# Attention of a two-layer trunk: V and ones as the stationary side of the second product, scores issued two pairs ahead, the first half piece of the modulation loaded first

## The chip, the cores and the metric

The program runs on the 8 cores of one Trainium2 chip. All cores run the same instructions on their own data: cores 0 to 3 each take one latent sequence of 1024 tokens, cores 4 to 7 each take four context sequences of 256 tokens. No core talks to another. The metric is the device time of the slowest core in microseconds (us). TensorE (PE) has two levels of its clock, 1.2 and 2.4 GHz; the profile shows the granted clock of a stretch as a share of the higher one. The other engines are VectorE (DVE), ScalarE (ACT), GpSimd (POOL) and SyncE (SP); the last two mostly start transfers here, and POOL's transfers also cast float32 weights to bf16.

## The reference, cut to what matters

Two layers follow each other. Each one normalises and modulates x, projects it, runs three token mixers (A attention, B gated DeltaNet, C gated MLP), and merges them. The part that is changed is attention in mixer A, with 8 heads of width 96 for q and k and 64 for v:

```python
s = jnp.einsum('bqhd,bkhd->bhqk', qi, k).astype(jnp.float32) * scale
pr = jax.nn.softmax(s, axis=-1)
o  = jnp.einsum('bhqk,bkhd->bqhd', pr.astype(v.dtype), v)
...
br = jnp.stack([o_a * jax.nn.silu(z_a), ...], axis=2)
```

The modulation of a layer is `silu(c) @ w_mod[l] + b_mod[l]`: shift, scale and gate. Shift and scale of layer 1 are computed in 8 half pieces of 256 columns.

## The kernel before, in words

**Stages.** Each engine has its own program, written out by hand, with semaphores between them; nothing is reordered by a scheduler. A layer goes through norm, phase A (projections and rotary embedding of q and k, then attention), the z projections of B and C, the convolution, the MLP, DeltaNet and the merge. Attention runs between the last copy of kT (`a_qkT`, L890, on ACT) and the first projection behind it (`silu_zT`, L417, on PE).

**Attention.** Scores are held transposed: 128 keys on the partitions, queries along the free axis. A step ("pair") is one head, one half of the queries (512) and two blocks of 128 keys. `items` lists 80 of them: 4 head pairs, 2 query halves, 2 heads of the pair, 5 pairs of key blocks. Five steps of one head and one query half make a group; there are 16 groups in a layer. For each step:

- `a_S` on PE: two matmuls with 512 columns (L499) put 128x1024 scores into one of two double banks (`SP2`, tiles pp0 and pp1).
- ACT takes the exponential of all 1024 columns (L912) into one of two bf16 buffers `PT`. It waits for the scores, and for the product that read this buffer two steps earlier.
- The second product on PE (L521): eight matmuls with a 128x128 block of `PT` as the stationary side and `vx` as the moving side, 65 columns: V of the head and a column of ones, so that the 65th column of the result is the sum of the softmax. The result has queries on the partitions.

PE issues the scores of step n+1 ahead of the second product of step n. The results of a group add up in one bank of two (`PO`), which DVE sets to zero first (L1202).

At the end of a group DVE takes the reciprocal of the four columns of sums (L1218, 128x4), multiplies, and puts the head's half into `opair`. After the second head of a pair PE turns the four blocks of `opair` round (L528), and DVE multiplies the result into `brT`, which holds silu(z) (L1053, a helper `tt` that all DVE products share).

**The modulation of layer 1** runs inside the attention of layer 0. At steps 8, 17, 26, ... 71 PE does `mod_half` (L387: 16 weight loads and 16 matmuls of one column) with the half piece in `wm`, DVE adds the bias (`mod_piece`), and POOL loads the next half piece (`load_half`, L1664) once PE has done with the one before. `wm` is one buffer.

**POOL's queue** at this place: after its last work in phase A it starts the transfers zb, qkv0 and zc (L1531, weights of the stages behind attention, 1 MB each as bf16) and then the first half piece of `wm`:

```python
load(l, "zb"); load(l, ("qkv", 0))
w.wait_ge(*pe_a.at("kv_end", l)); load(l, "zc")
if l == 0:
    for k in range(8): load_half(1, k, (1, k - 1) if k else None)
```

Of the kernel before, what the change touches and what calls it, by code (L numbers as in the profile page):

```python
# [8 lines left out]
F32 = mybir.dt.float32  # L9
BF16 = mybir.dt.bfloat16  # L10
ALU = mybir.AluOpType
# [74 lines left out]
def emit(tables):  # L86
# [38 lines left out]
    with contextlib.ExitStack() as st:  # L125
# [91 lines left out]
        vx = r.buf([10, 8, 65], BF16)  # L217
# [5 lines left out]
        ckvc = [r.buf([256]) for _ in range(2)]  # L223
# [3 lines left out]
        rt, ru = r.buf([8, 32]), r.buf([8, 32])  # L227
# [5 lines left out]
        kg32 = r.buf([8, 64])  # L233
# [8 lines left out]
        opair = r.buf([4, 128], BF16)  # L242
        rden = r.buf([4])
# [101 lines left out]
        def qk_rows(n):  # L345
            return qnb[n % 3] if n < 8 else ktok[:, n - 8, :]

# [13 lines left out]
        def tensor_program(pe):  # L361
            w = Waiter(pe)
# [130 lines left out]
            def a_S(l, idx):  # L493
# [3 lines left out]
                ps = bank(SP2, ("S", l, idx), act_attn, ("PT", l, idx))  # L497
# [5 lines left out]
            def attention(l):  # L503
# [3 lines left out]
                a_S(l, 0)  # L507
                for idx, (hp, hf, hl, kb) in enumerate(items):
                    h = hp * 2 + hl
                    if kb == 0:  # L510
                        po = bank(PO, ("po", l, idx), dve_attn, ("opair", l, idx + 4))
                        pov = po[:, 0:260].rearrange("p (j e) -> p j e", j=4)
                        w.wait_ge(*dve_attn.at("zero", l, idx))
                    if idx + 1 < len(items):
                        a_S(l, idx + 1)
                    if l == 0 and idx % 9 == 8 and idx // 9 < 8:
                        mod_half(1, idx // 9)
                    w.wait_ge(*act_attn.at("PT", l, idx))
# [1357 lines left out]
```

## Time and profile before

| | us |
|---|---|
| median of 3 runs | 1851.76 |
| lowest and highest run | 1851.67 and 1868.35 |
| the profiled execution's own time | 1852.66 |
| its span on the slowest core (core 0) | 1850.6 |
| attention of layer 0, from its first weight load for scores to the first weight load of `silu_zT` | 190.68 to 307.86 |
| attention of layer 1, the same | 1115.43 to 1214.62 |

The spans of the cores lie between 1822.3 and 1850.6 us. In the rows below, L numbers are lines of the kernel before. PEld is PE's weight load. Tile names leave buffer numbers out: pp is a double bank of scores, ps a single bank, arena the big shared buffer in SBUF (qT, kT, vx, PT, opair and more).

### The profile page before, as it was taken

To read this page: it belongs to the slowest core of one execution; us is meant where nothing else is said; L and a number is where in the kernel's file an instruction comes from. 1 tells how busy PE (TensorE), PEld (TensorE's weight loads), DVE (VectorE), ACT (ScalarE), POOL (GpSimd) and SP (SyncE) were. 2 spreads that over 40 slices of the span, in tenths; PEclk is the share of its full clock that TensorE was granted. 3 is DMA by queue.
4 is the path that set the end of the run, shared out by engine and by line. 5 is a ranking of instruction groups with operands and counts; after the bars stand their busy time and mean duration, and the time that the engine had idled before them with its cause. 6 is when DMAs were issued, how large, how long until landed. Compare 5 with 4: busy or idle time off the path is not lost.

```text
span 1850.6 us, 30990 instructions; the slowest of 8 cores (1822.3 to 1850.6 us)
## 1 busy us (share of the span) xinstructions
PE 1454.8 (79%) x11281; PEld 981.7 (53%) x11348; DVE 853.1 (46%) x1579; ACT 696.7 (38%) x1276; POOL 503.2 (27%) x540
## 2 busy tenths in 40 slices
PE   0765478997799998678876656799958999969887
PEld 0543234573688887333343433346638988864333
DVE  0355122156467677224452551114465677752445
ACT  2455486442333333111133557844422333322110
POOL 0156100242453533100001561003335353520000
PEclk9988699998799999789988888999978999979889
DMA  9800732710000000644107005025100000032343
GB/s 214 108 14 10 91 47 38 104 24 12 1 2 24 24 17 9 102 69 69 23 1 123 15 9 80 2 29 79 23 12 1 24 2 24 24 64 47 62 69 114
DMA packets 92419, 83.60 MB, mean 45 GB/s; under 512 B 8048, under 2 KB 85872, under 8 KB 92272
## 3 DMA queue, kind: packets, MB, share of 16 engines
q0 software_dynamic: 65728, 58.04, 22.1%
q1 hardware_dynamic: 26544, 23.59, 4.3%
q8 instruction: 94, 1.54, 0.3%
q14 instruction: 53, 0.43, 0.1%
HBM read 128.90 MB, written 10.75 MB: 75 GB/s over the span
## 4 chain that ended last, share of the span: by engine, by line
PE 58%; DMA 10%; DVE 10%; ACT 8%; issue 7%; POOL 6%; DVEq 0%; ACTq 0%; POOLq 0%
PE pp L678 8%; PE pp L673 8%; PE pp L759 7%; DMA wr<-w_in 5%; ACT arena L912 4%; PE pp L417 4%; PE pp L754 3%; DVE arena L1053 3%; POOL arena L1553 3%; DMA wr<-w_mod 3%; PE pp L769 3%; PE pp L554 2%; PE pp L499 2%; PE ps L638 2%; PE pp L595 2%
## 5 line engine op out<-in xcount | busy, mean ns | idle before, releaser
L1053 DVE TENSOR_TENSOR arena<-pp,arena 128x512 f32<-128x512 f32 (+2 forms) x141 | 87.2, 628 | 214.6 <-ACT arena L1033 160.8
L759 PE MATMUL pp<-hT,wr 128*128 128x512 bf16 x602 | 152.7, 396 | 31.8 <-DMA wr<-w_in 30.8
L912 ACT ACTIVATE arena<-pp 128x1024 bf16<-128x1024 f32 x160 | 156.9, 1022 | 51.1 <-PE pp L499 50.2
L1053 DVE TENSOR_TENSOR arena<-twoI,pp 128x512 f32<-128x512 f32 x112 | 76.8, 686 | 143.1 <-PE pp L673 122.7
L991 ACT COPY arena<-pp 128x512 f32<-128x512 f32 x80 | 46.9, 586 | 223.0 <-PE pp L678 223.0
L1531 POOL DMA_DIRECT2D wr<-w_in x32 | 28.6, 897 | 374.2 <-PE pp L754 185.3
L759 PEld LDWEIGHTS pp<-hT,wr 128*128 128x128 bf16 x616 | 61.9, 101 | 111.5 <-issue 44.8
L678 PE MATMUL pp<-arena 128*128 128x128 f32 x768 | 108.0, 284 | 10.8 <-DVE arena L1053 7.7
L1053 DVE TENSOR_TENSOR arena<-arena 128x512 bf16<-128x512 f32 (+3 forms) x196 | 104.6, 551 | 23.2 <-POOL arena L1623 8.5
L1033 ACT ACTIVATE arena<-pp 128x512 f32<-128x512 f32 x77 | 46.0, 597 | 179.5 <-PE pp L759 177.8
L521 PEld LDWEIGHTS ps<-arena 128*128 128x128 bf16 x1280 | 53.6, 100 | 107.1 <-issue 103.9
L673 PE MATMUL pp<-arena 128*128 128x128 f32 x768 | 107.4, 283 | 2.1 <-DVE arena L1053 1.8
L499 PE MATMUL pp<-arena 100*128 100x512 bf16 x320 | 103.5, 408 | 2.5 <-ACT arena L890 2.5
L678 PEld LDWEIGHTS pp<-arena 128*128 128x128 f32 x768 | 93.0, 191 | 22.9 <-issue 22.1
L678 PE MATMUL pp<-wr 128*128 128x128 f32 x768 | 101.6, 275 | 0.0
L673 PE MATMUL pp<-wr 128*128 128x128 f32 x768 | 101.6, 275 | 0.1
L673 PEld LDWEIGHTS pp<-arena 128*128 128x128 f32 x768 | 93.5, 192 | 5.7 <-issue 2.9
L521 PE MATMUL ps<-arena 128*128 128x65 bf16 x1280 | 68.0, 198 | 35.6 <-ACT arena L912 31.7
L673 PEld LDWEIGHTS pp<-wr 128*128 128x128 f32 x768 | 93.3, 192 | 0.3 <-issue 0.2
L678 PEld LDWEIGHTS pp<-wr 128*128 128x128 f32 x768 | 93.2, 191 | 0.3 <-issue 0.2
L1053 DVE TENSOR_TENSOR wr<-twoI,pp 128x512 f32<-128x512 f32 x112 | 76.8, 686 | 24.4 <-PE pp L673 16.3
L754 PE MATMUL pp<-brT,wr 128*128 128x512 bf16 x302 | 82.3, 395 | 3.4 <-DVE brT L1061 3.2
(303 smaller groups left out, 2903.7 us busy)
## 6 DMA issues: line engine op xcount, KB each, us to landing
wr<-w_in POOLq DMA_DIRECT2D x28, 1024.0 KB, 13.4
wm<-w_mod POOLq DMA_DIRECT2D x16, 512.0 KB, 5.7
wr<-w_br POOLq DMA_DIRECT2D x6, 1024.0 KB, 11.9
wr<-w_mod POOLq DMA_DIRECT2D x4, 1024.0 KB, 38.4
x<-xin SPq DMA_DIRECT2D x8, 512.0 KB, 17.7
wr<-w_o POOLq DMA_DIRECT2D x4, 1024.0 KB, 12.6
y<-x SPq DMA_DIRECT2D x8, 512.0 KB, 2.6
nckv<-arena SPq DMA_DIRECT2D x16, 128.0 KB, 1.7
```

The costliest lines, as they stand in the source:

```text
L417: i = pe.matmul(out=ps[:], lhsT=wz[:, kc, j * 128:(j + 1) * 128], rhs=hT[:, kc, hf * 512:(hf + 1) * 512], start=(kc == 0), stop=(kc == 7))
L499: x = pe.matmul(out=ps[:, b * 512:(b + 1) * 512], lhsT=kT[0:100, h, (kb + b) * 128:(kb + b + 1) * 128], rhs=qT[0:100, h, hf * 512:(hf + 1) ...
L521: x = pe.matmul(out=pov[:, j, :], lhsT=PT[idx % 2][:, b * 512 + j * 128:b * 512 + (j + 1) * 128], rhs=vx[:, kb + b, h, :], start=False, st ...
L673: x = pe.matmul(out=ps[:, h * 128:(h + 1) * 128], lhsT=P[:, h, :], rhs=N0[d][:, h, :], start=True, stop=True)
L678: x = pe.matmul(out=ps[:, h * 128:(h + 1) * 128], lhsT=N1[d][:, h, :], rhs=P[:, h, :], start=True, stop=True)
L754: x = pe.matmul(out=yb[:], lhsT=wbr[:, kc, oc_ * 128:(oc_ + 1) * 128], rhs=brT[:, n * 4 + kc, hf * 512:(hf + 1) * 512], start=(kc == 0), s ...
L759: x = pe.matmul(out=gl[:], lhsT=wgp[:, kc, (oc_ % 4) * 128:(oc_ % 4 + 1) * 128], rhs=hT[:, kc, hf * 512:(hf + 1) * 512], start=(kc == 0), ...
L769: x = pe.matmul(out=ps[:], lhsT=mT[:, kc, tb * 128:(tb + 1) * 128], rhs=wo[:, kc, :], start=(kc == 0), stop=(kc == 7))
L912: act.activation(out=PT[idx % 2], in_=SP2.tile("S", l, idx)[:], func=AF.Exp, scale=SC).then_inc(*act_attn.up(("PT", l, idx)))
L991: act.copy(out=P, in_=v4(ps)).then_inc(*act_gdn.up(("P", it) + k))
L1053: return dve.tensor_tensor(out=out, in0=in0, in1=in1, op=op)
L1553: pool.tensor_tensor(out=s[:, lo:32], in0=s[:, lo:32], in1=mhalf[:, 0:32 - lo], op=ALU.pow).then_inc(*pool_a.up(("rs", l, n)))
```

## The change

V and the ones move to the stationary side. `vx` becomes 40 groups of three 64-column fields, V of an even head, ones, V of an odd head, so that any head's V and the ones stand next to each other (`v_and_ones`, 128 columns). `PT` is the moving side with 512 columns. The result of a group has V's 64 rows and 64 equal rows of sums on the partitions and the 512 queries along the free axis; it adds up with `start` and `stop`, so the memset goes, and it needs no turning round, so `opair` and the transposes go. DVE's end of a group is now a reciprocal of 64x512, a product with `brT` and a product with the bank.

PE issues the scores of step n+2 behind the wait for the exponential of step n and ahead of the second product of step n. POOL waits for the last copy of kT, in both layers, and in layer 0 starts the first half piece before zb. Some buffers lie elsewhere (`kg32` in `wm`, `ckvc` in `scr2`, `rt` and `rden` in `scr`), and the memset of the ones in `vx` writes 2560 columns in place of 80, early in phase A.

```diff
-        vx = r.buf([10, 8, 65], BF16)
+        vx = r.buf([40, 3, 64], BF16)
+        vx4 = vx.rearrange("p (n g) s d -> p n g s d", n=10)
...
-        kg32 = r.buf([8, 64])
+        kg32 = wm[:].rearrange("p a b -> p (a b)")[:, 0:1024].bitcast(F32).rearrange("p (h d) -> p h d", h=8)
...
-        opair = r.buf([4, 128], BF16)
-        rden = r.buf([4])
+        rden = scr[:, 0:512]
...
+        def v_and_ones(kb, h):
+            return vx[:, kb * 4 + h // 2, h % 2:h % 2 + 2, :].rearrange("p s d -> p (s d)")
...
                 a_S(l, 0)
+                a_S(l, 1)
                 for idx, (hp, hf, hl, kb) in enumerate(items):
                     h = hp * 2 + hl
                     if kb == 0:
-                        po = bank(PO, ("po", l, idx), dve_attn, ("opair", l, idx + 4))
-                        pov = po[:, 0:260].rearrange("p (j e) -> p j e", j=4)
-                        w.wait_ge(*dve_attn.at("zero", l, idx))
-                    if idx + 1 < len(items):
-                        a_S(l, idx + 1)
+                        po = bank(PO, ("po", l, idx), dve_attn, ("brA", l, idx + 4))
+                    w.wait_ge(*exps(idx).at("PT", l, idx))
+                    if idx + 2 < len(items):
+                        a_S(l, idx + 2)
                     if l == 0 and idx % 9 == 8 and idx // 9 < 8:
                         mod_half(1, idx // 9)
-                    w.wait_ge(*act_attn.at("PT", l, idx))
                     for b in range(2):
-                        for j in range(4):
-                            x = pe.matmul(out=pov[:, j, :], lhsT=PT[idx % 2][:, b * 512 + j * 128:b * 512 + (j + 1) * 128],
-                                          rhs=vx[:, kb + b, h, :], start=False, stop=(kb + b == 9), skip_group_check=True)
-                    x.then_inc(*pe_attn.up(("PV", l, idx)))
-                    if kb == 8 and hl == 1:
-                        ps = bank(TRB, ("oT", l, idx), dve_attn, ("brA", l, idx))
-                        w.wait_ge(*dve_attn.at("opair", l, idx))
-                        for j in range(4):
-                            x = pe.transpose(out=ps[:, j * 128:(j + 1) * 128], in_=opair[:, j, :], identity=identb[:])
-                        x.then_inc(*pe_attn.up(("oT", l, idx), ("attn_end", l)))
+                        x = pe.matmul(out=po[:], lhsT=v_and_ones(kb + b, h), rhs=PT[idx % 2][:, b * 512:(b + 1) * 512],
+                                      start=(kb + b == 0), stop=(kb + b == 9))
+                    x.then_inc(*pe_attn.up(("PV", l, idx), ("attn_end", l)))
...
-                dve.memset(ap=vx[:, :, :, 64:65], constant=1.0).then_inc(*dve_a.up(("vx1", l)))
+                dve.memset(ap=vx[:, :, 1, :], constant=1.0).then_inc(*dve_a.up(("vx1", l)))
...
+                    if kb == 8:
+                        po = PO.tile("po", l, idx - 4)
+                        own, ones = slice(hl * 64, hl * 64 + 64), slice(64 - hl * 64, 128 - hl * 64)
+                        br = brT[own, hp, hf * 512:(hf + 1) * 512]
+                        w.wait_ge(*pe_attn.at("PV", l, idx))
+                        w.wait_ge(*act_a.at("z", l, "za", hp, hf))
                         w.wait_ge(*dve_attn.now())
+                        dve.reciprocal(out=rden[own], in_=po[ones]).then_inc(*dve_attn.up())
                         w.wait_ge(*dve_attn.now())
+                        tt(rden[own], rden[own], br, ALU.mult).then_inc(*dve_attn.up())
+                        w.wait_ge(*dve_attn.now())
+                        tt(br, po[own], rden[own], ALU.mult).then_inc(*dve_attn.up(("brA", l, idx)))
...
                 phase_a(l)
+                w.wait_ge(*act_a.at("kT", l, 9))
+                if l == 0:
+                    load_half(1, 0, None)
                 load(l, "zb")
                 load(l, ("qkv", 0))
                 w.wait_ge(*pe_a.at("kv_end", l))
                 load(l, "zc")
                 if l == 0:
-                    for k in range(8):
-                        load_half(1, k, (1, k - 1) if k else None)
+                    for k in range(1, 8):
+                        load_half(1, k, (1, k - 1))
```

PE at the start of attention, before. Rows with L499 are scores, rows with L521 the second product; pp0 and pp1 are the two banks of scores, ps1 the bank of the first group.

```order
L499 MATMUL pp0<-arena 128x512 [waits d_seg,act_a]
L499 MATMUL pp0<-arena 128x512
L499 MATMUL pp1<-arena 128x512 [waits dve_attn]
L499 MATMUL pp1<-arena 128x512
L521 MATMUL ps1<-arena 128x65 [waits act_attn]
L521 MATMUL ps1<-arena 128x65 x7
L499 MATMUL pp0<-arena 128x512 x2
L521 MATMUL ps1<-arena 128x65 [waits act_attn]
```

The same place after the change; L508 are the scores, L528 the second product.

```order
L508 MATMUL pp0<-arena 128x512 [waits d_seg,act_a]
L508 MATMUL pp0<-arena 128x512
L508 MATMUL pp1<-arena 128x512 x2
L508 MATMUL pp0<-arena 128x512 [waits act_attn]
L508 MATMUL pp0<-arena 128x512
L528 MATMUL ps1<-arena 128x512 x2
L508 MATMUL pp1<-arena 128x512 [waits act_attn]
L508 MATMUL pp1<-arena 128x512
L528 MATMUL ps1<-arena 128x512 x2
```

Before, the wait for an exponential stands ahead of the second product and the next scores follow it; now the wait stands ahead of the scores of two steps later, and the second product, two matmuls in place of eight, comes behind these.

DVE at the ends of the first two groups of layer 0, before (psb holds the block that PE turned round, modcol the modulation):

```order
L1218 RECIPROCAL arena<-ps1 128x4 [waits pe_attn]
L1053 TENSOR_TENSOR arena<-ps1,arena 128x4x64 [waits dve_attn]
L1202 MEMSET ps1 128x260 [waits dve_attn]
L1053 TENSOR_TENSOR modcol<-ps0,colpt 128x2 [waits pe_mod,dve_norm]
L1218 RECIPROCAL arena<-ps2 128x4 [waits pe_attn]
L1053 TENSOR_TENSOR arena<-ps2,arena 128x4x64 [waits dve_attn]
L1053 TENSOR_TENSOR brT<-psb,brT 128x512 [waits pe_attn]
```

The same after the change:

```order
L1213 RECIPROCAL scr<-ps1 64x512 [waits act_a,pe_attn]
L1054 TENSOR_TENSOR scr<-scr,brT 64x512 [waits dve_attn]
L1054 TENSOR_TENSOR brT<-ps1,scr 64x512 [waits dve_attn]
L1054 TENSOR_TENSOR modcol<-ps0,colpt 128x2 [waits pe_mod,dve_norm]
L1213 RECIPROCAL scr<-ps2 64x512 [waits pe_attn,dve_attn]
L1054 TENSOR_TENSOR scr<-scr,brT 64x512 [waits dve_attn]
L1054 TENSOR_TENSOR brT<-ps2,scr 64x512 [waits dve_attn]
```

Each group now ends in three instructions with 512 columns, each behind the one before it, and the reciprocal grows from 4 columns to 512.

POOL between phase A and attention in layer 0, before (wr are the weight buffers, wm the half piece):

```order
L1531 DMA wr0<-w_in 128x8x512
L1531 DMA wr1<-w_in 128x8x512
L1531 DMA wr2<-w_in 128x8x512 [waits pe_a]
L1664 DMA wm<-w_mod 128x8x256
L1664 DMA wm<-w_mod 128x8x256 [waits pe_mod] x8
```

The same after the change:

```order
L1653 DMA wm<-w_mod 128x8x256 [waits act_a]
L1520 DMA wr0<-w_in 128x8x512
L1520 DMA wr1<-w_in 128x8x512
L1520 DMA wr2<-w_in 128x8x512 [waits pe_a]
L1653 DMA wm<-w_mod 128x8x256 [waits pe_mod] x8
```

The first half piece stands ahead of the three big transfers and behind a wait for ACT; the second half piece stands where it stood, behind all three.

## Rows read from the trace of the kernel before

**Rows 1.** Windows: start:end length, busy PE PEld DVE ACT POOL (instructions), PEclk, DMA share, GB/s.

```profile
218.74:231.36 12.62, 10.77 (x110) 5.67 (x111) 2.35 (x8) 7.96 (x8) 0.88 (x1) 0.67 0.35 43
1115.43:1124.45 9.02, 7.30 (x45) 2.84 (x46) 0.55 (x2) 6.29 (x6) 0.61 (x1) 0.50 1.23 200
1124.45:1214.62 90.17, 64.70 (x789) 30.98 (x788) 16.55 (x53) 72.75 (x75) 0.00 (x0) 0.99 0.13 21
310.00:330.00 20.00, 19.89 (x92) 9.11 (x93) 4.10 (x2) 8.20 (x13) 0.89 (x1) 1.00 0.33 45
```

**Rows 2.** Timeline, two steps of layer 1: start, duration, engine, line, instruction, [idle before].

```profile
1124.57 1.94 ACT L912 ACTIVATE arena<-pp 128x1024 bf16<-128x1024 f32 x2 [0.27 <-PE pp L499]
1125.71 0.32 PEld L521 LDWEIGHTS ps<-arena 128*128 128x128 bf16 x8 [0.82 <-issue]
1125.98 0.60 PE L499 MATMUL pp<-arena 100*128 100x512 bf16 x2
1126.68 1.94 ACT L912 ACTIVATE arena<-pp 128x1024 bf16<-128x1024 f32 x2 [0.17 <-PE pp L499]
```

**Rows 3.** Groups by line in 1124.45 to 1214.62: busy us, mean ns, idle before.

```profile
L912 ACT ACTIVATE arena<-pp 128x1024 bf16<-128x1024 f32 x75 | 72.8, 1021 | 15.8 <-PE pp L499 15.8
L1053 DVE TENSOR_TENSOR arena<-ps,arena 128x256 bf16<-128x256 f32 x16 | 6.8, 425 | 2.0 <-DVE arena L1218 0.5
```

**Rows 4.** Timeline, attention of layer 1: first weight load, first exponentials, end.

```profile
1115.43 0.14 PEld L499 LDWEIGHTS pp<-arena 100*128 100x128 bf16 x2 [1.43 <-issue]
1117.85 1.94 ACT L912 ACTIVATE arena<-pp 128x1024 bf16<-128x1024 f32 x2
1214.62 0.25 PEld L417 LDWEIGHTS pp<-hT,wr 128*128 128x128 bf16 x2
```

**Rows 5.** Timeline, attention of layer 0: POOL's first issue, first weight load, the stall, end.

```profile
187.66 2.77 POOL L1531 DMA_DIRECT2D wr<-w_in  x3
190.68 0.14 PEld L499 LDWEIGHTS pp<-arena 100*128 100x128 bf16 x2 [1.43 <-issue]
218.78 0.57 PE L387 MATMUL ps<-scb,wm 128*128 128x1 bf16 x16 [14.83 <-DMA wm<-w_mod]
307.86 1.42 PEld L417 LDWEIGHTS pp<-hT,wr 128*128 128x128 bf16 x8
```

**Rows 6.** DMA issues at 187.7, 189.5, 190.4 and 219.9 us: KB, us from issue to landing.

```profile
wr<-w_in POOLq DMA_DIRECT2D x1, 1024.0 KB, 14.7
...
wr<-w_in POOLq DMA_DIRECT2D x1, 1024.0 KB, 26.5
wm<-w_mod POOLq DMA_DIRECT2D x1, 512.0 KB, 28.2
...
wm<-w_mod POOLq DMA_DIRECT2D x1, 512.0 KB, 6.1
```

**Rows 7.** Reciprocals, one line each: ns min/median/max; then DVE groups of the whole span.

```profile
L1218 DVE RECIPROCAL arena<-ps x32: 182/183/184, 200.2 to 1213.5; 128x4 f32<-128x4 f32 x32
L1091 DVE RECIPROCAL stat<-stat x16: 151/156/164, 19.6 to 976.1; 128x1 f32<-128x1 f32 x16
...
L1218 DVE RECIPROCAL arena<-ps 128x4 f32<-128x4 f32 x32 | 5.8, 183 | 129.8 <-PE ps L521 129.7
L1091 DVE RECIPROCAL stat<-stat 128x1 f32<-128x1 f32 x16 | 2.5, 157 | 4.2 <-ACT stat L804 4.2
L1053 DVE TENSOR_TENSOR arena<-arena 128x512 f32<-128x512 f32 x48 | 33.9, 705 | 3.3
L1053 DVE TENSOR_TENSOR x<-x,arena 128x512 f32<-128x512 f32 x32 | 22.2, 692 | 3.3
L1053 DVE TENSOR_TENSOR arena<-pp,arena 128x512 bf16<-128x512 f32 x32 | 22.0, 687 | 53.8 <-POOL arena L1553 53.8
```

**Rows 8.** DVE's memset of a bank (columns as rows 3); DVE's first idle stretch in phase A (as rows 2).

```profile
L1202 DVE MEMSET ps<- 128x260 f32 x32 | 8.8, 275 | 10.9 <-ACT arena L890 5.1 <-DVE brT L1053 2.8 <-DVE arena L1053 2.6
...
88.82 1.01 DVE L1061 SCALAR_TENSOR_TENSOR arena<-pp,arena,rowpt 128x384 bf16<-128x384 f32 x2 [15.13 <-POOL arena L1560]
```

More of the change, by code:

```diff
@@ L222, in emit @@
         kr32 = [r.buf([32]) for _ in range(2)]
-        ckvc = [r.buf([256]) for _ in range(2)]
+        ckvc = [scr2[:, 512 + i * 256:768 + i * 256] for i in range(2)]
         krc = [r.buf([32]) for _ in range(2)]
@@ L226, in emit @@
         krt, kru = r.buf([32]), r.buf([32])
-        rt, ru = r.buf([8, 32]), r.buf([8, 32])
+        rt, ru = scr[:, 768:1024].rearrange("p (h d) -> p h d", h=8), r.buf([8, 32])
         cosq, sinq, cosk, sink = (r.buf([10, 32]) for _ in range(4))
@@ L346, in qk_rows, with exps @@
             return qnb[n % 3] if n < 8 else ktok[:, n - 8, :]
+        def v_and_ones(kb, h):
+            return vx[:, kb * 4 + h // 2, h % 2:h % 2 + 2, :].rearrange("p s d -> p (s d)")
+        def exps(idx):
+            return act_attn
         def v4(ps):
@@ L496, in a_S @@
                 h = hp * 2 + hl
-                ps = bank(SP2, ("S", l, idx), act_attn, ("PT", l, idx))
+                ps = bank(SP2, ("S", l, idx), exps(idx), ("PT", l, idx))
                 for b in range(2):
@@ L853, in a_k @@
                 w.wait_ge(*pe_a.at("v", l, n))
-                act.copy(out=vx[:, blocks[n], :, 0:64], in_=V0.rearrange("p (h d) -> p h d", h=8)).then_inc(*act_a.up(("vx", l, n)))
+                act.copy(out=vx4[:, blocks[n], :, 0:3:2, :], in_=V0.rearrange("p (g s d) -> p g s d", s=2, d=64)).then_inc(*act_a.up(("vx", l, n)))
             def a_cT(l, n):
@@ L1198, in phase_a @@
                 w.wait_ge(*act_a.at("kT", l, 9))
-                def zero(idx):
-                    if idx < len(items):
-                        dve.memset(ap=PO.tile("po", l, idx)[:, 0:260], constant=0.0).then_inc(*dve_attn.up(("zero", l, idx)))
-                w.wait_ge(*dve_attn.now())
-                zero(0)
                 for idx, (hp, hf, hl, kb) in enumerate(items):
@@ L1210, in phase_a @@
                         mod_piece(1, k, 2, MB.tile("modh", 1, k), "mch", 1, k)
-                    po = PO.tile("po", l, idx - kb // 2)
-                    pov = po[:, 0:260].rearrange("p (j e) -> p j e", j=4)
-                    if kb == 0:
+                    if kb == 8:
[4 more added lines that the diff above has]
+                        w.wait_ge(*act_a.at("z", l, "za", hp, hf))
                         w.wait_ge(*dve_attn.now())
-                        zero(idx + 5)
-                    if kb == 8:
-                        w.wait_ge(*pe_attn.at("PV", l, idx))
-                        dve.reciprocal(out=rden, in_=pov[:, :, 64]).then_inc(*dve_attn.up())
+                        dve.reciprocal(out=rden[own], in_=po[ones]).then_inc(*dve_attn.up())
                         w.wait_ge(*dve_attn.now())
-                        if hl == 0 and (hp, hf) != (0, 0):
-                            w.wait_ge(*pe_attn.at("oT", l, idx - 5))
-                        tt(opair[:, :, hl * 64:(hl + 1) * 64], pov[:, :, 0:64], rden.unsqueeze(2).to_broadcast([128, 4, 64]),
-                           ALU.mult).then_inc(*dve_attn.up(("opair", l, idx)))
-                        if hl == 1:
-                            w.wait_ge(*pe_attn.at("oT", l, idx))
-                            br = brT[:, hp, hf * 512:(hf + 1) * 512]
-                            w.wait_ge(*act_a.at("z", l, "za", hp, hf))
-                            tt(br, TRB.tile("oT", l, idx)[:, 0:512], br, ALU.mult).then_inc(*dve_attn.up(("brA", l, idx)))
+                        tt(rden[own], rden[own], br, ALU.mult).then_inc(*dve_attn.up())
+                        w.wait_ge(*dve_attn.now())
+                        tt(br, po[own], rden[own], ALU.mult).then_inc(*dve_attn.up(("brA", l, idx)))
             def b_diag(l, pi):
```

## The prediction, made before the changed kernel was run

> **What bounds the kernel now.** I read the windows first. In layer 1, with the clock at 2.4 GHz (granted 0.99), ACT is busy 72.75 of 90.17 us, PE 64.70 and DVE 16.55 [rows 1]: ACT leads, but waits 15.8 us for PE's scores [rows 3]. The timeline shows the loop behind it. Exponentials come in twos, 2.11 us from one two to the next (1124.57 to 1126.68). The first of a two ends after 1.02 us at 1125.59 [rows 2, 3]; the weight load of the second product begins 0.12 later, the next scores run from 1125.98 to 1126.58, and ACT starts again 0.10 after that [rows 2]. So a step costs half of (one exponential and one pass through PE), 1.055 us. Eighty of them are 84.4 us; the rest of the 99.2 us of layer 1's attention (1115.43 to 1214.62) [rows 4] is the start at 1.2 GHz and the turning round at the end of every second group. Layer 0 takes 117.2 us (190.68 to 307.86), since PE stands still for 14.83 us at step 8 until the half piece lands [rows 5].
>
> **The new loop.** Sizes first: PE's dense stretch has 92 matmuls of 512 columns in 19.89 us, 0.215 us each at 2.4 GHz [rows 1], so 0.43 at 1.2. Two of them take 0.60 in a record [rows 2]: 0.43 and 0.17 until the last column is out. A step now has four, 0.86 us. An exponential waits for the scores and the second product that PE issues after the exponential two before it; from the end of that one it is 0.12 and 0.03 to the first matmul, 0.86, 0.17 and 0.10, in all 1.28, where it was 1.09. Half of 1.02 + 1.28 is **1.15 us a step**, 0.09 more than before. A group of five takes 5.75.
>
> **DVE's end of a group.** This is the term that decides, and the trace does not show it: a reciprocal with 512 columns. The nearest rows are the same instruction: 157 ns with one column, 183 ns with four [rows 7]. Three columns cost 26 ns, 8.67 each; 183 and 508 times 8.67 are 4.59 us. The lower bound is a product that reads a bank with 512 columns, 0.69 us. The upper one takes the shortest of the one and the longest of the other, (184 - 151)/3 = 11 ns a column, 5.77 us [rows 7]. I take 4.59, because it is the same instruction and both its rows scatter less than they differ. The Trainium skill, "VectorE: DVE Perf Modes", First, the fixed hardware budget, says that Reciprocal is an iterated divide with a repeat count of 8; at that page's 0.96 GHz that is an estimate of 8.33 ns a column and 4.41 us, and the sum below would be -0.6 us in place of +3.7. The rows lie on the side of that rule, not of one column per cycle.
>
> Behind it come a product within SBUF, 0.705, and one that reads the bank, 0.687 [rows 7], each after a wait for the one before it: 0.12 after a reciprocal (2.0 us over 16) [rows 3], 0.10 after a product (3.3 over 32) [rows 7]. The service of a group is s = 4.59 + 0.12 + 0.705 + 0.10 + 0.687 + 0.10 = **6.30 us**. That is more than PE's 5.75. There are two banks, so PE's group g+2 waits until DVE has ended group g, and the wait stands ahead of everything else in PE's queue, the scores too. **DVE takes over the loop**, one group in 6.30 us.
>
> **Layer 1.** The first exponential starts 2.42 us after the first weight load [rows 4] and ends at 3.44; 0.15 later PE begins steps of 4 x 0.43 = 1.72, since the clock stays at 1.2 GHz until 9.02 us (granted 0.50) [rows 1]. Three steps end at 8.75, two more of 1.15 at 11.05, with the last column at 11.2: the first group. DVE then serves 14 groups before PE may begin the last one. For that, two exponentials are ready; its five steps cost 2 x 0.86 and 3 x 1.15, 5.2 us. Attention takes 11.2 + 14 s + 5.2 = 104.6 us against 99.2: **+5.4**.
>
> **Layer 0.** The first half piece is now issued when the last copy of kT ends, at 190.7, and lands between 6.1 us later (what one took alone) and 14.7 later (what the first 1 MB in line took) [rows 6], so by 205.4. PE asks for it at 190.68 + 11.2 + 4 x 1.15 = 206.5: no wait. But the second one is issued behind it, at about 207, and stands last in line. Transfers landed in the order of issue: the third 1 MB at 216.0, the half piece 2.6 us later [rows 6]. From POOL's first issue at 187.66 [rows 5] to that were 30.9 us for 3.5 MB. The same 3.5 MB now begin at 190.7 and end at 221.6, and 2.6 us more for the second half piece make 224.2. PE asks for it nine steps after the first, at some 217. **The stall moves from step 8 to step 17** and shrinks from 14.8 to about 7 us. Before, PE then worked at the lower level for 8.3 us (0.67 granted over 12.62 us) [rows 1]; so now until 232.7. The half piece's matmuls take 0.6 [rows 5], the second product 0.86, steps 18 and 19 each 1.72: group 3 is done at 229.5. Two slow steps and three of 1.15 end group 4 at 236.4. From 236.5 DVE serves groups 4 to 13, with five additions of the bias between them (0.3 each: a small instruction of 0.18 and its gap) [rows 7]: 236.5 + 10 s + 1.5 = 301.0, and 5.2 to PE's end at 306.2 against 307.86: **-1.7**.
>
> **The sum** is 24 s - 147.5 = +3.7 us for s of 6.30.
>
> **At nothing.** The memset of 2560 columns takes at most ten times the 0.28 us of 260 columns [rows 8]; DVE stands idle for 15.13 us there [rows 8], and without that cover it costs 2.8 us a layer. The zero memsets and transposes go from engines that then wait for others; their gain is in the step counts above. POOL's three big transfers begin 3 us later and are used behind attention, 85 us on. DVE ends the last two groups some 7.4 us after PE has gone on; PE's z projections come first, over 20 us [rows 1], before anything of the convolution needs DVE. The buffers that move keep their sizes.
>
> **The forecast.** The profiled execution has 1852.66 us, 0.9 above the median of 1851.76; I add to the median: 1851.8 + 3.7 = **1855.5 us**. About 1% (18.5 us) is what a measurement of this kernel tells from no change; this is inside.
>
> **Rivals.**
>
> 1. *The reciprocal costs one column per cycle, as the product does.* Then s is 2.4, and the loop of 1.15 bounds. Layer 1: 11.2 + 15 x 5.75 = 97.5, -1.7. Layer 0: 236.4 + 11 x 5.75 + six half pieces of 0.6 = 303.3, -4.6. About 1845.5. Against it: the step from 157 to 183 ns. Chance 0.10. If beside that the exponentials came back to back (0.92 us, from 1.94 for two [rows 2]), 27 groups would save another 5 x 0.23 each, 31 us: 1814. It needs both and my loop wrong: 0.03.
>
> 2. *The stall is gone altogether*: the second half piece passes the big transfers or lands before 217. Layer 0 is then 201.9 + 14 s + 2.1 + 5.2 = 297.4, -10.5, the sum -5.1, 1846.7. Against it: the landings in order [rows 6]. Chance 0.07.
>
> 3. *Clearly slower: DVE's service is longer yet.* Its place is the end of a group, its price 24 us of time for each us of s. From s = 6.92 on, a reciprocal of 5.2 us or 9.9 ns a column, the kernel is over 1% slower; at the upper bound of 5.77, s is 7.48 and the time 1851.8 + 32 = 1884. For it: no row has more than four columns. Against: the middle of the rows lies lower. Chance 0.07.
>
> The forecast, with the sum of 24 s - 147.5 and s between 5.9 and 6.7, keeps 0.73. The change may also fail to do what it says at the first half piece: by the upper bound it lands 1.1 us ahead of PE's request, so a late landing costs a us or two and is inside the range.
>
> **Range and chances.** s of 5.9 gives -6, 6.7 gives +13; rivals 1 (its first part) and 2 lie at -6 and -5. The landing of the second half piece adds 2 us to either side. That is 1844 to 1867; the rest, rival 3 and the back-to-back case, is left out. Faster by over 1%: only the back-to-back case, 0.03. Slower by over 1%: rival 3, 0.07. Within 1%: 0.90.
>
> **What the profile after would show.** The 64x512 reciprocal's mean: 4.6 us (forecast), 0.7 (rival 1), over 5.2 (rival 3). DVE busy over nine tenths of attention, and PE's wait ahead of the first scores of a group put down to DVE's product into brT; in rival 1 ACT waits for PE and DVE is half idle. PE's wait for wm: none before the first 16 one-column matmuls, some 7 us before the second 16. The second half piece landing at about 224. Attention of layer 1 near 104.6 us, of layer 0 near 115.5. It would be wrong if the steps between the ends of groups are not 1.15 us, or if attention's time moves by other than these terms.

## The result and the profile after the change

The change makes the kernel a little faster: a median of 1841.79 us, where 13 runs of the kernel before taken beside it have 1851.76. In some executions of either kernel the cores of one half of the chip run at a lower clock and take some per cent longer; without those the ratio is 0.9944, with a 95% interval from 0.9929 to 0.996, or 10.4 us less. The forecast of 1855.5 us had the small change with the wrong sign, and the time lies 2.2 us below the range. "Within 1%" held, but not because the mechanism was right: the first two rivals lay within 1% too.

Attention is where the time went. Over the cores of the one profiled execution of each kernel, the medians are:

| median of the 8 cores, us | before | after |
|---|---|---|
| attention of layer 0 | 115.5 | 106.35 |
| attention of layer 1 | 99.1 | 96.3 |
| PE standing still for a half piece of the modulation | 13.7 | 6.95 |

The profiled execution after the change took 1837.5 us, its slowest core (core 4) a span of 1836.0. In the kernel after, L508 are the scores, L528 the second product, L913 the exponentials, L1213 the reciprocal, L1054 DVE's products, L396 the modulation, L1520 and L1653 POOL's transfers.

The windows of core 4 (columns as in [rows 1]) are the start of attention in layer 1, the rest of it, the stretch behind the stall in layer 0, and the dense stretch behind attention:

```profile
1105.80:1115.00 9.20, 7.23 (x17) 2.35 (x19) 0.00 (x0) 5.49 (x6) 3.63 (x4) 0.52 0.91 137
1115.00:1202.10 87.10, 72.76 (x297) 24.13 (x301) 70.53 (x45) 73.49 (x76) 0.00 (x0) 1.00 0.18 28
228.00:234.20 6.20, 5.98 (x21) 2.08 (x19) 1.76 (x2) 3.07 (x3) 0.87 (x1) 0.52 0.67 85
310.00:330.00 20.00, 19.89 (x92) 9.07 (x93) 3.53 (x2) 6.80 (x12) 0.89 (x1) 1.00 0.33 52
```

In layer 1 three engines now stand close together at 70 to 74 of 87.1 us, and none is full. DVE, at 16.55 of 90.17 us before [rows 1], has 70.53. That is 81%, not the nine tenths and more that the forecast needs. The groups by line from 1117 to 1202 us, nearly the same stretch (busy us, mean ns, idle before), say who waits for whom:

```profile
L913 ACT ACTIVATE arena<-pp 128x1024 bf16<-128x1024 f32 x74 | 71.8, 1021 | 13.2 <-PE ps L528 13.2
L1213 DVE RECIPROCAL scr<-ps 64x512 f32<-64x512 f32 x15 | 50.3, 3355 | 25.0 <-PE ps L528 25.0
L508 PE MATMUL pp<-arena 100*128 100x512 bf16 x146 | 43.2, 377 | 12.8 <-ACT arena L913 12.8
```

The second row holds the answer: the reciprocal took 3355 ns, not 4590, and DVE waits 25.0 us for PE ahead of it. ACT waits for PE's second product, and PE for ACT; in these rows nobody waits for DVE. The timeline of DVE (start, duration, engine, line, instruction, [idle before]) shows the start of one group, the next from end to end, and the start of the one behind it:

```profile
1128.60 3.36 DVE L1213 RECIPROCAL scr<-ps 64x512 f32<-64x512 f32 x1 [1.01 <-PE ps L528]
...
1134.10 3.35 DVE L1213 RECIPROCAL scr<-ps 64x512 f32<-64x512 f32 x1 [0.56 <-PE ps L528]
1137.55 0.69 DVE L1054 TENSOR_TENSOR scr<-scr,brT 64x512 f32<-64x512 f32 x1
1138.35 0.69 DVE L1054 TENSOR_TENSOR brT<-ps,scr 64x512 bf16<-64x512 f32 x1
1140.05 3.36 DVE L1213 RECIPROCAL scr<-ps 64x512 f32<-64x512 f32 x1 [1.01 <-PE ps L528]
```

DVE's service ends at 1139.04, 4.94 us after it began; with the 0.1 us to whatever follows, s, the service of a group, is about 5.05. Then it waits 1.01 us for PE. From 1128.60 to 1140.05 are two groups, 5.725 us each, five steps of 1.145. PE's loop is the bound. The timeline of the exponentials in layer 0 has the step itself:

```profile
212.91 1.94 ACT L913 ACTIVATE arena<-pp 128x1024 bf16<-128x1024 f32 x2 [0.35 <-PE ps L528]
...
214.08 0.59 PE L508 MATMUL pp<-arena 100*128 100x512 bf16 x2 [0.35 <-ACT arena L913]
214.51 0.59 PE L528 MATMUL ps<-arena 128*128 128x512 bf16 x2
...
215.20 1.94 ACT L913 ACTIVATE arena<-pp 128x1024 bf16<-128x1024 f32 x2 [0.35 <-PE ps L528]
```

Two exponentials take 2.29 us from one two to the next, 1.145 a step, where [rows 2] have 2.11. ACT stands for 0.35 us in every two, and what it waits for is L528, the second product that has to be done with the buffer of `PT`. The scores are not what it lacks.

Layer 1 gets shorter although its step is longer, and the kernel before shows why. These are two neighbouring rows of its ACT in layer 1 (core 0), and a row of its waits from 1124.45 to 1214.62 (engine, line waited for, us in total, times, longest):

```profile
1128.79 1.94 ACT L912 ACTIVATE arena<-pp 128x1024 bf16<-128x1024 f32 x2 [0.17 <-PE pp L499]
1132.24 1.94 ACT L912 ACTIVATE arena<-pp 128x1024 bf16<-128x1024 f32 x2 [1.52 <-PE pp L499]
...
PE psb L528 <- DVE arena L1053: 7.7, 8, 1.0
```

At the end of every second group PE turned `opair` round, and waited for DVE ahead of that, 7.7 us in the eight times of the layer. The next two exponentials then came after 3.45 us, where others came after 2.11 [rows 2]. That is 1.34 us more, eight times, some 10.7 us, and with the turning round it is gone. Eighty steps that are 0.09 us longer take 7.2 us of it back. What is left, some 3.5 us, is an estimate near the 2.8 measured.

In layer 0, POOL's issues and the stall (timeline, same columns):

```profile
194.84 1.00 POOL L1653 DMA_DIRECT2D wm<-w_mod  x1 [3.42 <-ACT arena L891]
195.84 2.64 POOL L1520 DMA_DIRECT2D wr<-w_in  x3
...
210.61 0.88 POOL L1653 DMA_DIRECT2D wm<-w_mod  x1 [12.13 <-PE ps L396]
...
227.57 0.56 PE L396 MATMUL ps<-scb,wm 128*128 128x1 bf16 x16 [7.41 <-DMA wm<-w_mod]
```

And the DMA row of the second half piece, issued at 210.61 (KB, us from issue to landing):

```profile
wm<-w_mod POOLq DMA_DIRECT2D x1, 512.0 KB, 16.8
```

The 14.83 us ahead of step 8 [rows 5] are gone. PE stands still once, at step 17, for 7.41 us on this core (5.0 to 9.6 on the eight), until the second half piece is there, 16.8 us after its issue behind the three big transfers.

### The profile page after: what moved, and what is told of

It is laid out like the page before. It is cut to its first block, busy times and chain, and to the rows that moved or that the text cites. A ratio compares the mean times of both kernels' runs of the same rounds, so it can differ in the third digit from the quotient of the medians.

```text
span 1836.0 us, 29077 instructions; the slowest of 8 cores (1807.8 to 1836.0 us)
## 1 busy us (share of the span) xinstructions
PE 1473.1 (80%) x10242; PEld 967.8 (53%) x10324; DVE 974.1 (53%) x1563; ACT 696.0 (38%) x1276; POOL 502.3 (27%) x540
## 4 chain that ended last, share of the span: by engine, by line
PE 60%; DVE 10%; DMA 9%; ACT 8%; issue 7%; POOL 5%; DVEq 0%; ACTq 0%; POOLq 0%
PE pp L679 8%; PE pp L674 8%; PE pp L760 7%; DMA wr<-w_in 5%; ACT arena L913 4%; PE pp L426 4%; PE pp L755 3%; DVE arena L1054 3%; POOL arena L1542 3%; PE pp L508 3%; DMA wr<-w_mod 3%; PE pp L770 3%; PE pp L555 3%; PE ps L528 2%; PE ps L760 2%
## 5 line engine op out<-in xcount | busy, mean ns | idle before, releaser
L1054 DVE TENSOR_TENSOR arena<-pp,arena 128x512 f32<-128x512 f32 (+2 forms) x125 | 81.9, 655 | 210.9 <-ACT arena L1034 155.7
L913 ACT ACTIVATE arena<-pp 128x1024 bf16<-128x1024 f32 x160 | 156.6, 1022 | 42.0 <-PE ps L528 42.0
L1054 DVE TENSOR_TENSOR arena<-twoI,pp 128x512 f32<-128x512 f32 x112 | 76.8, 685 | 144.8 <-PE pp L674 124.2
L1213 DVE RECIPROCAL scr<-ps 64x512 f32<-64x512 f32 x32 | 107.4, 3355 | 54.3 <-PE ps L528 54.2
L1520 POOL DMA_DIRECT2D wr<-w_in x32 | 28.4, 892 | 371.7 <-PE pp L755 183.2
L508 PE MATMUL pp<-arena 100*128 100x512 bf16 x320 | 100.5, 398 | 30.0 <-ACT arena L913 27.5
L679 PE MATMUL pp<-arena 128*128 128x128 f32 x768 | 108.1, 284 | 11.3 <-DVE arena L1054 8.1
L674 PE MATMUL pp<-arena 128*128 128x128 f32 x768 | 107.6, 283 | 2.0 <-DVE arena L1054 1.8
L1054 DVE TENSOR_TENSOR arena<-arena 128x512 f32<-128x512 f32 (+3 forms) x176 | 90.1, 530 | 15.7 <-POOL arena L1612 8.5
L528 PE MATMUL ps<-arena 128*128 128x512 bf16 x304 | 95.7, 392 | 3.0 <-ACT arena L913 1.6
L1054 DVE TENSOR_TENSOR wr<-twoI,pp 128x512 f32<-128x512 f32 x112 | 76.8, 685 | 23.8 <-PE pp L674 15.2
L1065 DVE TENSOR_REDUCE arena<-scr 128x8 f32<-128x768 f32 (+2 forms) x68 | 50.7, 745 | 69.0 <-ACT scr L942 52.7
```

What stands on the lines that cost most here:

```text
L508: x = pe.matmul(out=ps[:, b * 512:(b + 1) * 512], lhsT=kT[0:100, h, (kb + b) * 128:(kb + b + 1) * 128], rhs=qT[0:100, h, hf * 512:(hf + 1) ...
L528: x = pe.matmul(out=po[:], lhsT=v_and_ones(kb + b, h), rhs=PT[idx % 2][:, b * 512:(b + 1) * 512], start=(kb + b == 0), stop=(kb + b == 9))
L674: x = pe.matmul(out=ps[:, h * 128:(h + 1) * 128], lhsT=P[:, h, :], rhs=N0[d][:, h, :], start=True, stop=True)
L679: x = pe.matmul(out=ps[:, h * 128:(h + 1) * 128], lhsT=N1[d][:, h, :], rhs=P[:, h, :], start=True, stop=True)
L913: act.activation(out=PT[idx % 2], in_=SP2.tile("S", l, idx)[:], func=AF.Exp, scale=SC).then_inc(*act_attn.up(("PT", l, idx)))
L1054: return dve.tensor_tensor(out=out, in0=in0, in1=in1, op=op)
```

## The experiments

The theory after the result: the loop with its 1.145 us a step bounds attention in both layers, because the reciprocal is shorter than was taken; DVE would take over only from a service of 5.73 us on. The rivals: DVE bounds already; or the gain came all from the transfer; or the order of the scores made it. Attention times below are medians over the 8 cores of the profiled execution, layer 0 and layer 1, and so is the stall, PE's wait for half pieces. A time that is called a single run has no interval.

### The transfer alone: the kernel before with the first half piece loaded first

```diff
                 phase_a(l)
+                if l == 0:
+                    load_half(1, 0, None)
                 load(l, "zb")
...
-                    for k in range(8):
-                        load_half(1, k, (1, k - 1) if k else None)
+                    for k in range(1, 8):
+                        load_half(1, k, (1, k - 1))
```

> The kernel before, with one edit: POOL starts the first half piece of layer 1's modulation ahead of zb, qkv0 and zc. Theory: the change is two gains that add up, the shorter stall in layer 0 and the new second product in both layers. Then this edit alone moves the stall from step 8 to step 17 and shortens it from about 13 to 15 us to 5 to 9 us; attention of layer 0 on core 0 takes 110 to 113 us (before 117.2, after the change 109.5), attention of layer 1 stays at 99.1 us, and the whole is 5 to 7 us faster, ratio 0.996 to 0.998. Rival, all of the gain is the order of the transfers: layer 0 at 109.5 us and ratio 0.9944. Rival, the order gains nothing since the big transfers hold up the second half piece just as long: layer 0 at 117 us and ratio 1.000.

Measured: attention 107.7 and 99.15 us, a stall of 6.0, 1845.04 us, ratio 0.9964 with 0.995 to 0.9977. That is -7.8 us in layer 0 and nothing in layer 1. The half piece accounts for most of the gain. Core 0, where 110 to 113 us were expected, took 107.2.

### The product alone: the change with the loads in the old order

```diff
-                if l == 0:
-                    load_half(1, 0, None)
                 load(l, "zb")
...
-                    for k in range(1, 8):
-                        load_half(1, k, (1, k - 1))
+                    for k in range(8):
+                        load_half(1, k, (1, k - 1) if k else None)
```

> The changed kernel with POOL's transfers in the order of before: zb, qkv0 and zc ahead of the first half piece, all behind the last copy of kT. Theory: the new second product alone gains 2.9 us a layer, the stall is back at step 8 with 15 to 18 us (it begins 3 us later and PE arrives no later): layer 0 at 114 to 117 us, layer 1 at 96.3, the whole 0 to 6 us faster than before, ratio 0.997 to 1.000. Rival, the gain of the new product is tied to the order of the transfers: layer 1 at 96.3 but layer 0 over 118 us. Rival, the product gains nothing in layer 0: 117 to 120 us.

Measured: attention 114.1 and 96.3 us, a stall of 14.2, 1846.89 us, ratio 0.9979 with 0.9967 to 0.9992. Layer 1 is where the whole change has it, 2.8 us under before; layer 0 gains 1.4, with the stall about as long as before, and shorter than the 15 to 18 expected. So the gain is not the transfer's alone. In attention of layer 0 the two parts add up, 7.8 and 1.4 to the 9.15 of the whole. In time they are worth 0.36% and 0.21%, 6.7 and 3.9 us, each known to some 2.4 us: together 10.6, by which the 10.4 of the whole is accounted for.

### Is DVE the bound? A copy in the place of the reciprocal

The 64x512 reciprocal is left out and a copy stands there. In the spare time of two groups of layer 1 stand reciprocals of other sizes, 1 to 256 columns.

```diff
+  if l and idx // 5 in (2, 3):
...
+      dve.reciprocal(out=o_, in_=i_).then_inc(*dve_attn.up())
-  dve.reciprocal(out=rden[own], in_=po[ones]).then_inc(*dve_attn.up())
+  dve.tensor_copy(out=rden[own], in_=po[ones]).then_inc(*dve_attn.up())
```

> The changed kernel with a copy of the 64x512 sums in place of their reciprocal, so the softmax is not divided rightly; in groups 2 and 3 of layer 1 DVE also takes small reciprocals (1, 4 and 64 columns of a bank, 4 columns 65 apart, 4 columns of SBUF, 256 columns of a bank) to see what a column costs. Theory: DVE's service of 5.07 us is below the loop's 5.73 us a group, so DVE bounds nothing and the copy changes nothing: layer 1 at 96.3 us within 0.5, layer 0 as after the change. Rival, DVE still holds the loop up at the ends of groups: layer 1 drops by 2 us or more. The small reciprocals: if a column costs 6.3 ns throughout (3355 less 157 over 511), 256 columns take 1.75 us, 64 take 0.55 us and 4 dense columns 0.18 us; if the first four columns cost 8.7 each as forecast, the 64 lie at 0.7 us.

Measured: attention 108.4 and 96.65 us, 1842.89 us in a single run. Half of DVE's service is gone, and attention is no shorter; layer 0 is 2 us longer, and its stall is 8.55 us in place of 6.95. DVE is not the bound. The groups by form around the small reciprocals (1132 to 1142 us; busy us, mean ns, idle before):

```profile
L1221 DVE RECIPROCAL scr<-ps 64x256 f32<-64x256 f32 x1 | 1.8, 1750 | 0.1
L1221 DVE RECIPROCAL scr<-ps 64x64 f32<-64x64 f32 x2 | 1.1, 550 | 0.2
L1221 DVE RECIPROCAL scr<-ps 64x4 f32<-64x4 f32 x4 | 0.7, 175 | 0.4
L1221 DVE RECIPROCAL scr<-scr 64x4 f32<-64x4 f32 x2 | 0.3, 170 | 0.2
L1221 DVE RECIPROCAL scr<-ps 64x1 f32<-64x1 f32 x2 | 0.3, 159 | 5.2 <-PE ps L528 5.2
```

From 1 to 64, 256 and 512 columns are 159, 550, 1750 and 3355 ns: (3355 - 159)/511 = 6.25 ns a column, and the points between lie on that line (6.21 to 64, 6.24 to 256). From 1 to 4 columns it is (175 - 159)/3 = 5.3 from the bank, two of the four with columns side by side and two with columns 65 apart; in SBUF the four columns take 170. The slope that I read, 8.67 from 157 ns in SBUF and 183 in the bank, came from rows that differ in more than their columns. Of their 26 ns, 16 are columns by these rows, 2 lie between the one column in SBUF (157) and in the bank (159), and 8 between the 175 here, on 64 partitions, and the 183 before, on 128; where those 8 come from is not shown.

### The order of the scores: the change with the scores one pair ahead

```diff
-                a_S(l, 1)
...
-                    w.wait_ge(*exps(idx).at("PT", l, idx))
-                    if idx + 2 < len(items):
-                        a_S(l, idx + 2)
+                    if idx + 1 < len(items):
+                        a_S(l, idx + 1)
                     if l == 0 and idx % 9 == 8 and idx // 9 < 8:
                         mod_half(1, idx // 9)
+                    w.wait_ge(*exps(idx).at("PT", l, idx))
```

> The changed kernel with the scores issued one pair ahead as before: scores of step n+1, then the wait for the exponential of step n, then the second product. Theory: PE's pass between two exponentials holds the same four matmuls in either order, so a step stays at 1.145 us and layer 1 at 96.3 us within 1. Rival, issuing two pairs ahead is what gains: a step at 1.2 us or more, layer 1 at 100 us or more. Rival, it costs: layer 1 at 94 us or less.

Measured: attention 107.25 and 96.2 us, 1838.37 us in a single run. The order alone is worth nothing that can be seen: layer 1 is the same, and layer 0 has a stall of 8.35 us. The timeline of the exponentials tells why:

```profile
1130.03 2.06 ACT L912 ACTIVATE arena<-pp 128x1024 bf16<-128x1024 f32 x2 [0.23 <-PE pp L508]
1132.32 2.06 ACT L912 ACTIVATE arena<-pp 128x1024 bf16<-128x1024 f32 x2 [0.23 <-PE pp L508]
```

The same 2.29 us for two. ACT now waits for the scores (L508), which stand behind the second product in PE's queue; in the change it waits for the second product (L528), which stands behind the scores. Either way an exponential starts once both are through, since with two buffers it needs both.

### Where DVE takes over: one more reciprocal of 192 columns in each group

```diff
   dve.reciprocal(out=rden[own], in_=po[ones]).then_inc(*dve_attn.up())
+  w.wait_ge(*dve_attn.now())
+  dve.reciprocal(out=scr[own, 512:704], in_=po[ones, 0:192]).then_inc(*dve_attn.up())
```

> The changed kernel with a second reciprocal of 64x192 columns, whose result nothing reads, at the end of every group. By 6.26 ns a column it costs 1.35 us and a gap of 0.10, so DVE's service rises from 5.07 to 6.52 us, above the loop's 5.73. Theory, the prediction's step from a long service to the time was right and only the reciprocal's size was wrong: DVE takes over, layer 1 is 11.2 + 14 x 6.52 + 5.2 = 107.7 us (96.3 without it), groups 6.5 us apart, and DVE busy almost throughout. Rival, the two banks and the waits leave more slack or less than that: layer 1 at 97 to 103 us, or over 112 us (every group's service then adds to the loop, 96.3 + 16 x 1.45 = 119).

Measured: attention 114.15 and 107.6 us, 1860.57 us in a single run, where 7 runs of the kernel before have 1853.57. Groups by line in layer 1 (1117 to 1200 us):

```profile
L1213 DVE RECIPROCAL scr<-ps 64x512 f32<-64x512 f32 x12 | 40.3, 3355 | 14.9 <-PE ps L528 13.7
L508 PE MATMUL pp<-arena 100*128 100x512 bf16 x125 | 39.0, 393 | 20.4 <-ACT arena L913 12.7 <-DVE brT L1054 7.7
L1215 DVE RECIPROCAL scr<-ps 64x192 f32<-64x192 f32 x11 | 14.9, 1355 | 1.1
```

PE now waits for DVE's product into `brT`, the sign that the prediction named. With s = 5.05 + 1.355 + 0.11 = 6.52, the prediction's own sum for layer 1 is 11.2 + 14 x 6.52 + 5.2 = 107.7. For layer 1 the step from a long service to the time was right; the service was not that long. For layer 0 the same sum gives 236.5 + 10 x 6.52 + 1.5 + 5.2 - 190.68 = 117.7 us, 3.5 more than measured; some of what makes layer 0 shorter than its sum is told below.

### A third buffer for the exponentials

```diff
-        PT = [r.buf([1024], BF16) for i in range(2)]
+        PT = [r.buf([1024], BF16) for i in range(3)]
...
-                    if idx >= 2:
-                        w.wait_ge(*pe_attn.at("PV", l, idx - 2))
+                    if idx >= 3:
+                        w.wait_ge(*pe_attn.at("PV", l, idx - 3))
```

> The changed kernel with three buffers for the exponentials in place of two, so that an exponential waits for the second product of three steps earlier. Theory: the loop of 1.145 us holds an exponential back until both the scores and the second product of the step before the last are done; with the third buffer only the scores remain, 0.12 + 0.03 + 0.43 + 0.17 + 0.10 = 0.85 us of PE behind an exponential of 1.02, a step of 0.94 us or a group of 4.7. DVE's service of 5.07 us then bounds: layer 1 at 10.9 + 14 x 5.07 + 4.5 = 86 to 88 us, layer 0 at 97 to 100. Rival, scores alone hold the loop and the buffer does not matter: layer 1 at 95 to 96.5. Rival, PE itself is the bound: layer 1 at 91 to 94.

Measured: attention 99.35 and 86.15 us, 1823.24 us for the profiled execution. One buffer more than in the change is worth 10 us in layer 1, and 7 in layer 0, where the stall has grown to 9.4. The waits of layer 1 (1110 to 1190 us; engine, line waited for, us in total, times, longest), and behind them two reciprocals on the timeline:

```profile
ACT arena L913 <- PE pp L508: 7.0, 17, 0.7
PE pp L508 <- DVE brT L1054: 4.4, 13, 0.7
```

```profile
1124.74 3.36 DVE L1213 RECIPROCAL scr<-ps 64x512 f32<-64x512 f32 x1
1129.78 3.35 DVE L1213 RECIPROCAL scr<-ps 64x512 f32<-64x512 f32 x1
```

The wait for `PT` is gone, and a group takes 5.04 us: s, back to back. Now DVE is the bound, as the forecast had it, at a group of 5.05 in place of 6.30.

### The transfers spread: each big transfer behind a half piece

```diff
                 if l == 0:
                     load_half(1, 0, None)
+                    for k, name in ((1, "zb"), (2, ("qkv", 0)), (3, "zc")):
+                        load_half(1, k, (1, k - 1))
+                        load(l, name)
+                    for k in range(4, 8):
+                        load_half(1, k, (1, k - 1))
...
-                w.wait_ge(*pe_a.at("kv_end", l))
```

> The changed kernel with the three big transfers of layer 0 spread: half piece 1 goes out as soon as PE has done with half piece 0, then zb; half piece 2, then qkv0; half piece 3, then zc. Theory: the stall at step 17 is only the second half piece standing behind 3 MB; with the big transfers behind it, each with 10 us of its own, no half piece is late. Layer 0 loses the stall of 5 to 9.6 us and the slow steps behind it: 97 to 100 us (106.4 as the median of the cores after the change), layer 1 unchanged at 96.3. Rival, the stall moves on to step 26 or 35, behind zb or qkv0: layer 0 at 103 us or more.

Measured: attention 98.35 and 96.3 us, and a stall of 0.1. PE's wait is gone, and layer 0 is 8.0 us shorter than in the change. The single run's 1858.87 us says nothing of the whole: on its two longest cores, 2 and 3, the granted clock was below that of the others outside attention too (0.909 and 0.915 over the span, to 0.922 and more). Cores 4 to 7 end at 1830.6 us at the latest, where they ended at 1836.0 in the change.

### Both: three buffers and the transfers spread

The edits of the last two kernels together, on top of the change.

> The changed kernel with both: three buffers for the exponentials and the three big transfers spread. Theory: the two gains add up, since one is the stall and the other the loop: layer 0 at 88 to 92 us (DVE's 5.07 us a group and eight additions of the bias), layer 1 at 86 to 88, in all 25 to 29 us under the change and 35 to 39 under the kernel before, ratio 0.979 to 0.982. Rival, with shorter groups the half pieces come too late again (a load of 6.5 us and a step of nine groups' steps at 9 us leave little): layer 0 at 95 us or more.

Measured: attention 91.35 and 86.3 us, a stall of 2.6, 1817.42 us, ratio 0.9783, with a wide interval from 0.9686 to 0.988, behind which stand three runs of this kernel. The same kernel in more runs:

> The kernel of e8_spread_three_buffers again in more rounds, for its interval. Theory: attention takes 24 us less than before in layer 0 and 13 us less in layer 1, 37 of 1851.8 us less what the work behind it gives back: a ratio of 0.979 to 0.983. Rival: much of the gain is given back behind attention, where transfers or another clock wait: 0.986 or more.

Measured: attention 91.3 and 86.15 us, 1817.56 us over 5 runs, ratio 0.9813 with 0.9797 to 0.983. Attention is 37.2 us shorter than before, the time 34.6: little is given back. This beats both kernels. With faster steps PE asks for the half pieces sooner, so a stall of 2.6 us comes back, in one to three places, which the kernel with the transfers alone did not have.

### Both, with a copy in the place of the reciprocal

Again the reciprocal is left out and a copy of 512 columns stands there.

> Three buffers, the transfers spread, and a 64x512 copy in the place of the reciprocal (the reciprocal is left out). Theory: with three buffers the bound is DVE's service of a group, 5.06 us (the reciprocal of 3.355 us in it); without the reciprocal it is below 2.5 us, so the exponentials come back to back, about 0.95 us from one to the next in place of 1.145, and layer 1's attention takes 96.3 - 80 x 0.195 = 81 (79 to 83) us, layer 0's 84 to 88; PE waits for DVE nowhere. Rival: with three buffers PE or the scores' own chain bounds, not DVE: layer 1 stays at 86 and layer 0 at 91, as with the reciprocal.

Measured: attention 89.35 and 79.9 us, 1806.21 us in a single run. Layer 1 is as expected, 6 us shorter than with the reciprocal; layer 0 is 1.35 us above the expectation, and PE stands still for 4.15 us. The timeline of ACT in layer 1:

```profile
1129.21 7.51 ACT L913 ACTIVATE arena<-pp 128x1024 bf16<-128x1024 f32 x8
```

Eight exponentials without a gap, 0.94 us each. That is what back-to-back exponentials give: with a third buffer and this order DVE's reciprocal is what stood between.

### Both, with the scores one pair ahead

Three buffers and the spread transfers, and in PE's loop the edit that puts the scores one pair ahead.

> Three buffers, the transfers spread, but the scores issued one pair ahead as before. Theory: with one pair ahead the next scores stand behind the second product, so an exponential still waits for both, 1.28 us after the exponential two before it, whatever the number of buffers: 1.145 us a step, layer 1's attention 96 to 97 us, layer 0's 97 to 101. Rival: the third buffer alone gives the gain and the order is worth nothing: layer 1 86 to 87, layer 0 91 to 93.

Measured: attention 97.4 and 96.1 us, 1831.72 us in a single run. ACT's row in layer 1 (1100 to 1165 us):

```profile
L912 ACT ACTIVATE arena<-pp 128x1024 bf16<-128x1024 f32 x54 | 52.6, 1022 | 11.3 <-PE pp L508 11.3
```

It waits for the scores again, 11.3 us, and the step is back at 1.145. The third buffer without the new order is worth as little as the new order without the third buffer; the two together are worth 10 us in layer 1 and 6 in layer 0 (97.4 to 91.35).

## Why the prediction was wrong, point by point

- **The reciprocal, the term of the sum that failed.** "8.67 each ... 4.59 us" was mis-sized: 3.355 us, 6.25 ns a column. So s is 5.05 and not 6.30, under the loop's 5.73, and "DVE takes over the loop" does not happen. The two rows [rows 7] were of the same instruction, but one with SBUF as its source and one with a bank; their difference of 26 ns was read as columns alone. Of the points measured afterwards, the bank's own 1 and 4 columns differ by 16 ns. Between a slope over three columns and a decision at 512, such an error is multiplied by 170.
- **The Trainium skill's rule.** "VectorE: DVE Perf Modes", First, the fixed hardware budget, gives the repeat count of 8 that seemed to bear the 8.67 out; that it means 8 cycles a column was the prediction's reading. At that page's 0.96 GHz, 6.25 ns are by estimate 6 cycles; the measurement decides, and it does not agree with that reading. So the nearness of 8.33 and 8.67 bore nothing out.
- **The turning point was not priced.** The forecast lay 0.55 us from the point at which PE's loop bounds (s below 5.75, a reciprocal below 4.04 us). Between that point and rival 1's 0.7 us for a reciprocal stood no case, though the loop gives one time for all of them. Rival 1 was in effect "anything under 4.04 us", and 0.10 was too little for that.
- **The loop.** 1.15 us a step was right: 1.145. So were its causes, four matmuls of 512 columns in the pass. The change makes the step longer than before by 0.09 us, and the third buffer shows that the loop was the bound: with it layer 1 fell by 10 us.
- **Layer 1 in rival 1's regime.** 97.5 us against 96.3 to 96.4. Its start was about the 11.2 us worked out (1105.80 to the first reciprocal at 1117.15 is 11.35; in layer 0, 194.39 to 205.65 is 11.26). Five steps of 1.145 in place of 1.15 are 0.4 over 15 groups, and the first weight load behind attention starts some 0.5 us before the last product's last column is out.
- **Layer 0.** The first half piece comes in time: no wait. PE asks for the second one 25.8 us after attention's start (26.3 worked out), it is there 33.2 after (33.5), and the stall is 7.4 us on core 4 (some 7). Where rival 1 gave 112.6 us in all, core 4 took 107.9. The parts: 1.2 us less up to the end of group 4, for the most part since the lower clock behind the stall held for some 6.2 us and not 8.3; 3.0 in the 11 groups after it, 63.9 us against 66.9, as the loop's 63.0 leave 0.15 us for each of the six half pieces and not 0.6; and 0.55 at the end. That the half pieces' matmuls lie in PE's own wait for ACT, 0.35 us in every two steps, would explain the 0.15; no run takes them out to show it.
- **At nothing.** The memset and the three big transfers cost nothing that can be seen. The memset took 2.19 us in each layer on core 4, where 2.8 was the bound, and no engine's wait is put down to it. Behind the attention of layer 0, up to 420 us, PE waits for no weight buffer on cores 0 and 4.
- **The range** ended at 1844: the -6 us of s = 5.9 and of rival 1, less the 2 us put on the landing. With the 4.7 us of layer 0 and the 1.1 of layer 1 above taken off, rival 1's time becomes 1839.7; measured were 1841.8, and the 2.1 us between are not accounted for. Its back-to-back case counts 27 groups where its own two sums have 15 and 11; with 26 it is 1815.6 and not 1814.

What stays open: the profiled executions differ by 15.2 us, 1852.66 to 1837.5, where the medians of the runs differ by 10. The profiled execution after the change is the fastest of its 13 runs, 4.3 us under their median, and the one before lies 0.9 above its own; that is the difference. Within the profiles, part of it is the stretch between the two attentions, in which nothing was changed: 807.5 us on core 0 before and 803.5 on core 4 after. No run here says what varies there. The 12 us by which the two attentions are shorter are enough for the 10.4 of the runs.

## What to carry to other kernels

A cost per column that decides a case must come from rows that differ in columns only, and over more than three of them; where it has to be stretched 100 times, name the value at which the bound changes and give each side of it its own time and chance. In a loop of two engines count what the next step needs from both: issuing the scores sooner paid nothing while two buffers made an exponential wait for the second product, and a third buffer paid nothing with the old order, but both together took 10 us off an attention of 96. And a transfer that stalls an engine should go ahead of the ones whose results are used 85 us later, for every piece and not only the first.

## What the runs showed of the hardware that was not expected

- The reciprocal on DVE takes 6.25 ns a column over 1 to 512 columns (159, 550, 1750, 3355 ns for 1, 64, 256, 512); at 512 columns that is 4.9 times a product's 688 ns.
- After a wait of 7.41 us PE ran for 6.2 us at a granted clock of 0.52, with the first matmuls of 512 columns 0.43 us apart. In the kernel before it was some 8.3 us, by the 0.67 of [rows 1], after a wait of 14.83.
- A copy of 512 columns from a bank took DVE as long as a product of 512 columns, 689 ns against 688.
